# Splitting long VectorE steps, a new placing rule in a planned order, and a top-256 search of two bits a round

## The chip, the cores and the metric

The kernel runs on one core of a Trainium2 chip. A core has engines that run their own instruction lists in order and meet at semaphores: PE (matrix products), DVE (vector work), ACT (activation functions and scaled copies), POOL (here it only issues indirect gathers) and SP (here it only issues plain DMAs). Sixteen DMA engines move data. The metric is device time of one launch in microseconds; lower is better.

## The reference, cut to what matters

One step of a decoder layer for a prompt of 1024 tokens and a sample batch of 8 x 4 tokens (with 2048 cached tokens each). For every token: a sparse attention that keeps the 256 keys with the highest scores of a light indexer, a retention with a carried state, an output projection, and then a feed-forward layer that picks 128 of 16384 single-neuron experts (8 heads x 16) and reads their rows `u` and `v`.

```python
sc = indexer_scores(qi_b, wi_b, ki)                       # (tokens, keys), later keys at -inf
_, sel = lax.top_k(sc, 256)                               # 256 highest scores, ties to the earlier key
# attention over the selected keys, retention, output projection, residual h
s1, s2 = ...                                              # product keys, 128 each
v1, i1 = lax.top_k(s1, 16); v2, i2 = lax.top_k(s2, 16)
sv, si = lax.top_k(v1[..., :, None] + v2[..., None, :], 16)
eid = ...; gate = softmax(sv)
hval = einsum('thkd,td->thk', u_emb[eid], xb)             # 128 dots of 1024 per token
y = einsum('thk,thkd->td', gate * gelu(hval), v_emb[eid]) # 128 weighted rows of 1024 per token
```

## The kernel before

Tokens are worked on in nine tiles: 0 to 7 are 128 prompt tokens each, 8 is the sample (32 tokens). A tile has a *front* (scores, search for the limit of the 256 highest, `mask`, attention with `soften`, retention with `decayed`, `carried`, `retained`) and a *back* (out-projection, `norm`, product keys, `top`, `cand`, `best`, `pick`). The last instruction of `pick` step 7 (line 1736) raises `chosen`: from then on the tile's 128 expert numbers per token are known. The input projection of tiles 6, 7 and 8 (`piece`, line 1015) is done in one pass in the middle of the run.

Expert rows come in through a ring of 8 slots. POOL gathers one row of `u` and `v` for each of 128 tokens into a slot (line 2107, 1 MB in 128 pieces of 8 KB). A *unit* is a pair of slots: DVE makes the dots with the tokens (line 1746), ACT makes from them gelu, coefficient and a diagonal (lines 2008, 2012, 2018), and PE adds the weighted `v` rows into `yacc` (`sums`, line 1216), which frees the slots. A tile of 128 tokens has 64 units, the sample 16. When a tile's last sums are in, ACT copies `yacc` out (`ycopy`) and DVE normalises it (`finish`).

`topk` finds the limit by bisection over 32 bits: in each round ACT counts the scores above a trial value with one pass over all keys (Sign with a running sum, line 2033), DVE reads the count and sets the next bit (lines 1572 and 1573). The sample's pass covers 32 rows of 2080 keys. `mask` then settles ties by a running count and writes the masked scores.

The order is made ahead by a planner, `make_schedule`: each stream is a list of `Step`s with an engine, a cost and a lag; the planner keeps a clock for PE and one for DVE and takes at each point, of the steps that can start within `NEAR` of the first, the one with the earliest due time. Dots (`unit`) and `sums` compete by due times; `seed` and `finish` have the lowest and so go first. All engines issue in this one order, POOL too: a gather of key pages for the sample stands in POOL's list between gathers of expert rows, and waits there for its buffer with all that is behind it.

Of the kernel before, what the change touches and what calls it, by code (L numbers as in the profile page):

```python
# [50 lines left out]
CUTS = 32  # L51
# [133 lines left out]
def freed_later(name):  # L185
# [16 lines left out]
    if kind == "wffn":  # L202
        return ("norm", name[1], 0)
    if kind == "wfin":
        return ("finish", name[1], 0)
# [40 lines left out]
def front_steps(t):  # L246
# [4 lines left out]
    if t < TILES:  # L251
# [22 lines left out]
    else:  # L274
# [33 lines left out]
def back_steps(t):  # L308
# [9 lines left out]
    steps += [Step("norm", t, 0, "D", 7.0, 0, 0.3), Step("pack", t, 0, "", 0, 1, 0.0), Step("nT", t, 0, "P", 3.0, 1, 1.8)]  # L318
# [63 lines left out]
PERIOD, ROW, LATENCY, NEAR = 400.0, 2.62, 3.4, 0.4  # L382
# [4 lines left out]
def make_schedule():  # L387
# [31 lines left out]
    rowed = {}  # L419
# [26 lines left out]
    def candidates():  # L446
        for kind, stream in heads():
# [9 lines left out]
            if what in ("load", "fetch") and t:  # L457
                if t > 1 and not projected:
                    continue
                ready = max(ready, mixed[t - 1], projected[0] if t > 1 else 0.0)  # L460
            if what == "resid":
# [12 lines left out]
        if t in seeded and (t, k) in weighed:  # L474
            yield "P", weighed[t, k] + 1.0, t * PERIOD + PERIOD * k / units(0), "sums"
        t = len(finished)
        if t in kept and (t + 1 in seeded or t == TILES):
            if t in rowed:
                yield "D", rowed[t], -1e8, "finish"
            elif not blocked(("frow", t, 0)):  # L480
                yield "P", kept[t] - 2.0, -1e8, "frow"

    while len(finished) <= TILES:
# [4 lines left out]
        else:  # L488
# [3 lines left out]
            _, start, _, kind = min(near, key=lambda c: c[2])  # L492
            start = max(clock[on], start)
        if kind in ("front", "back", "project"):
# [10 lines left out]
            if what == "keys":  # L505
                keyed[t] = end
            if what == "mixT":
# [35 lines left out]
        else:  # L543
            t = len(finished)
            s.append(("finish", t, 0))
            listed.add(s[-1])
            clock["D"] = finished[t] = start + 5.0
# [3 lines left out]
def build(nc, x_p, x_s, cache_k, cache_v, cache_ik, state_in, pages, w_in, w_out, w_q, sk, uv,  # L551
# [15 lines left out]
    rope_by = [16 * (1 + max(tiles[-1] + 1 - len(EARLY_TILES), 0)) for tiles in PASSES]  # L567
    score_no = {n[1:]: k for k, n in enumerate(n for n in short if n[0] == "score")}
# [11 lines left out]
    with ExitStack() as ctx:  # L580
# [32 lines left out]
        cut = sb("cut", [P, 10])  # L613
# [86 lines left out]
        def compared(t):  # L700
            return (spare[:, 1024:1536].bitcast(BF16)[:, 0:(t + 1) * P] if t < TILES else
# [108 lines left out]
        def _(sp):  # L810
# [48 lines left out]
            for what, t, part in schedule:  # L859
# [116 lines left out]
                elif what == "finish":  # L976
# [414 lines left out]
        def _(dve):  # L1391
# [160 lines left out]
            def topk(t, part):  # L1552
# [3 lines left out]
                count, flag, at = cut[0:R, 0:1], cut[0:R, 1:2].bitcast(I32), cut[0:R, 2:3].bitcast(I32)  # L1556
                sign, least = cut[0:R, 3:4], cut[0:R, 4:5]
                if part == 0:
                    if t == SAMPLE:
                        tt(scs[:, PAST:SL], scs[:, PAST:SL], s32[:, 396:428], ALU.add)  # L1560
                    link(V.memset(cut[0:R, 2:3], 0.0))
                    V.memset(sign, 1.0).then_inc(cut_ready, 1)
                    return
                dve.wait_ge(counted, CUTS * (t - 2) + part)
                if part == 1:
                    link(V.tensor_scalar(sign, count, float(2 * TOPK - 1 - N), 2.0, ALU.is_ge, ALU.mult))
                    link(V.tensor_scalar(sign, sign, -1.0, None, ALU.add))
                    link(V.tensor_scalar(least, sign, float(2 * TOPK - 1 - N), None, ALU.mult))
                    V.memset(cut[0:R, 2:3], -2.0).then_inc(cut_ready, 1)
                    return  # L1570
                bit = CUTS - part
                link(V.tensor_scalar(flag, count, least, float(2 ** bit), ALU.is_lt, ALU.mult))  # L1572
                ins = V.scalar_tensor_tensor(at, flag, 2 ** bit // 2, at, ALU.bitwise_xor, ALU.bitwise_xor)  # L1573
                if bit:
                    ins.then_inc(cut_ready, 1)
                else:
                    link(ins)

            def mask(t, part):
# [5 lines left out]
                else:  # L1585
                    R = rows(t)
                    a = sc[:, 0:(t + 1) * P] if t < TILES else scs
                    low, sign = cut[0:R, 2:3], cut[0:R, 3:4]
                    limit, count, step = cut[0:R, 6:7], cut[0:R, 7:8], cut[0:R, 8:9]
                    link(V.scalar_tensor_tensor(limit, low, -TINIEST, low, ALU.is_le, ALU.mult))  # L1590
                    link(V.tensor_scalar(limit, limit, sign, -1.0, ALU.mult, ALU.mult))
                    link(V.scalar_tensor_tensor(step, limit, ULP, limit, ALU.mult, ALU.add))
                    link(V.tensor_tensor(low, limit, step, ALU.min))
                    link(V.tensor_tensor(limit, limit, step, ALU.max))
                    link(V.tensor_scalar(compared(t), a, limit, 0.0, ALU.is_ge, ALU.add, accum_out=count))
                    link(V.tensor_scalar(step, count, float(TOPK), CHOSEN, ALU.is_lt, ALU.mult))
# [641 lines left out]
```

## Time and profile before

| | |
|---|---|
| median of 3 runs | 3518.82 us (3516.37 to 3525.71) |
| the profiled execution, its own time | 3523.75 us |
| its span, first to last instruction | 3521.9 us |
| PE, DVE, ACT, POOL busy | 2567.4, 2286.3, 1451.4, 1213.9 us |
| bytes moved by DMA | 1279 MB, of which 1128 MB through POOL's queue |
| first gather of expert rows, last dot | 309.5 us, 3508 us |

Busy times are of instructions; waiting for a semaphore is not in them. The span starts with the first instruction; the run's own time is 1.85 us longer.

### The profile page before, as it was taken

How to read it: one execution, taken by the hardware profiler on the slowest of the kernel's cores; microseconds unless marked ns; L12 is line 12 of the kernel's file. 1: busy time of each engine (PE TensorE's matmuls, PEld its weight loads, DVE VectorE, ACT ScalarE, POOL GpSimd, SP SyncE). 2: the span in 40 equal slices, each digit the busy share in tenths (PEclk: the TensorE clock that was granted, in tenths of full speed). 3: DMA queues.
4: the chain of work that ended last, by engine and by line, in shares of the span. 5: the costliest groups of instructions: out<-in, count | busy, mean ns of one | idle time of the engine just before them, and what ended most of it. 6: DMA issues, size and time to landing. Idle time of an engine off the chain costs nothing.

```text
span 3521.9 us, 36322 instructions
## 1 busy us (share of the span) xinstructions
PE 2567.4 (73%) x11039; PEld 1250.4 (36%) x11039; DVE 2286.3 (65%) x6398; ACT 1451.4 (41%) x4069; POOL 1213.9 (34%) x1084
## 2 busy tenths in 40 slices
PE   8994766675787865885799965785786765665757
PEld 7872322231344521341355621441432312222312
DVE  4337788668755588578856687568964468443655
ACT  2222445343622245645622346646622583332222
POOL 0002344344433334233423334334433433343443
PEclk9997878987899977898899997898987877788879
DMA  5644999999999999989999999889899887998998
GB/s 186 229 142 203 394 408 420 412 403 410 415 421 410 405 376 422 379 351 421 356 382 405 395 374 420 320 331 421 349 409 373 335 327 287 367 385 366 362 421 334
DMA packets 207347, 1279.13 MB, mean 363 GB/s; under 512 B 26417, under 2 KB 42449, under 8 KB 65425
## 3 DMA queue, kind: packets, MB, share of 16 engines
q0 software_dynamic: 155520, 1128.34, 78.8%
q1 hardware_dynamic: 51632, 148.47, 11.3%
q8 instruction: 89, 1.46, 0.2%
q14 instruction: 106, 0.86, 0.1%
HBM read 1251.14 MB, written 20.72 MB: 361 GB/s over the span
## 4 chain that ended last, share of the span: by engine, by line
DMA 32%; PE 31%; DVE 19%; ACT 8%; issue 5%; POOL 4%; SPq 0%; DVEq 0%; ACTq 0%; POOLq 0%
DMA weights<-in_uv,eid 28%; PE yacc L1216 11%; PE bank L1015 9%; DVE weights L1746 8%; POOL weights L2107 3%; PE bank L1176 3%; PE bank L1134 2%; ACT diag L2018 2%; ACT spare L2033 1%; ACT coef L2012 1%; PE bank L1071 1%; DVE weights L1679 1%; DVE weights L1402 1%; DVE weights L1675 1%; DMA out_ik_s<-spare 1%
## 5 line engine op out<-in xcount | busy, mean ns | idle before, releaser
L2107 POOL DMA_INDIRECT weights<-in_uv,eid x1056 | 1183.5, 1121 | 2129.7 <-PE yacc L1216 1632.8
L1746 DVE CUSTOM_DVE_ANT_0 weights<-weights,xp 128x1024 f32<-128x1024 f32 x1056 | 1272.6, 1223 | 791.2 <-DMA weights<-in_uv,eid 784.0
L1216 PE MATMUL yacc<-weights,diag 128*64 128x512 f32 (+1 forms) x4224 | 1270.6, 722 | 638.9 <-ACT diag L2018 638.6
L1216 PEld LDWEIGHTS yacc<-weights,diag 128*64 128x64 f32 (+1 forms) x4224 | 303.0, 155 | 1434.0 <-ACT diag L2018 928.2
L2008 ACT ACTIVATE gl<-hv 128x2 f32<-128x2 f32 x528 | 106.9, 202 | 1319.4 <-DVE hv L1746 1318.3
L2018 ACT ACTIVATE diag<-main,coef 128x64 f32<-128x64 f32 x1024 | 300.4, 340 | 31.9 <-PE yacc L1216 15.8
L2033 ACT ACTIVATE spare<-kv,cut 128x384 bf16<-128x384 f32 (+6 forms) x224 | 252.8, 1129 | 61.8 <-DVE cut L1573 44.3
L2012 ACT ACTIVATE coef<-gl,gate 128x1 f32<-128x1 f32 x1056 | 253.4, 287 | 17.3
L1015 PE MATMUL bank<-weights 128*128 128x256 f32 (+1 forms) x896 | 195.1, 377 | 1.1 <-DVE xp L1661 1.0
L1015 PEld LDWEIGHTS bank<-weights 128*128 128x128 f32 x896 | 166.9, 194 | 23.6 <-issue 1.7
L1134 PE MATMUL bank<-weights 128*128 128x512 f32 (+1 forms) x288 | 141.7, 627 | 9.9 <-DMA weights<-in_w_out 9.9
L1176 PEld LDWEIGHTS bank<-weights 128*128 128x128 f32 x1152 | 138.5, 200 | 28.2 <-issue 24.3
L1176 PE MATMUL bank<-weights 128*128 128x128 f32 (+1 forms) x1152 | 143.9, 285 | 4.9 <-ACT weights L1984 3.4
L1015 PE MATMUL bank<-Hb,spare 128*128 128x256 f32 (+3 forms) x520 | 115.7, 373 | 8.6 <-DVE xp L1661 8.6
L1679 DVE FIND_INDEX8 weights<-weights 128x8 uint32<-128x128 f32 (+1 forms) x396 | 108.7, 286 | 0.0
L1572 DVE TENSOR_SCALAR cut<-cut 128x1 int32<-128x1 f32 (+1 forms) x217 | 45.3, 209 | 94.6 <-ACT spare L2033 92.9
L1015 PEld LDWEIGHTS bank<-Hb,spare 128*128 128x128 f32 (+1 forms) x520 | 86.8, 180 | 41.6 <-issue 23.2
L1675 DVE MAX8 weights<-weights 128x8 f32<-128x128 f32 (+1 forms) x396 | 95.7, 282 | 8.6 <-ACT weights L1994 7.7
L1086 PEld LDWEIGHTS bank<-kv,mid 128*128 128x128 f32 x576 | 73.5, 200 | 65.6 <-ACT mid L1955 35.1
L1110 PE MATMUL bank<-kv,spare 128*128 128x512 f32 (+3 forms) x192 | 84.3, 552 | 14.8 <-DVE tiny L1624 13.6
L1086 PE MATMUL bank<-kv,mid 128*128 128x64 f32 x576 | 81.1, 288 | 17.1 <-ACT mid L1955 17.0
L1015 PE MATMUL bank<-ahead,spare 128*128 128x256 f32 (+1 forms) x400 | 91.8, 384 | 1.0 <-DVE xp L1661 1.0
(292 smaller groups left out, 2654.2 us busy)
## 6 DMA issues: line engine op xcount, KB each, us to landing
weights<-in_w_out SPq DMA_DIRECT2D x72, 512.0 KB, 11.1
weights<-in_w_in SPq DMA_DIRECT2D x26, 1024.0 KB, 5.0
weights<-in_uv,eid POOLq DMA_INDIRECT x1056, 12.1
Hb<-h_scratch SPq DMA_DIRECT2D x7, 1700.0 KB, 11.1
Hb<-in_w_in SPq DMA_DIRECT2D x22, 512.0 KB, 15.1
ahead<-in_w_in SPq DMA_DIRECT2D x20, 512.0 KB, 13.1
h_scratch<-spare SPq DMA_DIRECT2D x52, 128.0 KB, 11.1
mid<-in_w_in SPq DMA_DIRECT2D x10, 512.0 KB, 10.5
```

The source lines that it names most:

```text
L1015: mm = nc.tensor.matmul(b[0:R, 0:w], xT[t][:, k, 0:R], rhs[k], start=(k == 0), stop=(k == KC - 1))
L1086: mm = nc.tensor.matmul(o[:, g * HD:(g + 1) * HD], mid[:, m % 2, k * P:(k + 1) * P], vall[:, kt, HD * (g % 2):HD * (g % 2) + HD], start=(k ...
L1134: mm = nc.tensor.matmul(b[0:R, :], mixT[:, k, 0:R], wout_sb[i % 4][:, 512 * (k - k2):512 * (k - k2 + 1)], start=(k == 0), stop=(k == KC - 1))
L1176: mm = nc.tensor.matmul(b[:, (h % 4) * R:(h % 4 + 1) * R], wq_sb[:, k, h * P:(h + 1) * P], nT[:, k, 0:R], start=(k == 0), stop=(k == KC - 1))
L1216: mm = nc.tensor.matmul(yacc[p0:p0 + W, 512 * j:512 * (j + 1)], diag[:, n % 4, 0:W], ring[:, n % RING, D + 512 * j:D + 512 * (j + 1)], sta ...
L1675: ins = V.max(vals[:, half], a)
L1679: ins = V.max_index(idxs[:, half], vals[:, half], a)
L1746: ins = V.tensor_tensor_reduce(u, u, xp[:, t % 2, s % 2 if t < TILES else 0, :], 1.0, 0.0, ALU.mult, ALU.add, hv[:, n % RING:n % RING + 1])
L2012: ins = A.activation(coef[:, c + s:c + s + 1], gl[:, c + s:c + s + 1], ACT.Copy, scale=gates[:, g:g + 1])
L2018: A.activation(diag[:, n % 4, 0:W], select[:, 0:W], ACT.Copy, scale=coef[:, n % RING:n % RING + 1]).then_inc(diag_ready, 1)
L2033: A.activation(compared(t), a, ACT.Sign, bias=cut[0:R, 2:3], scale=cut[0:R, 3:4], accum_out=cut[0:R, 0:1]).then_inc(counted, 1)
L2107: pool.indirect_dma_start(dst, None, table, bass.IndirectOffsetOnAxis(ap=ids, axis=0)).then_inc(s, 16)
```

## The change

Four things. `mask` becomes 4 steps (6 for the sample), `norm` three, `finish` two, each of which the planner may place by itself. In the planner, a unit or sums step that could have started 5 us ago or more is taken before all others; `finish` gets a due time in place of the lowest. The search for the limit has 16 rounds in place of 32: ACT counts at three trial values in each round and DVE sets two bits from the three counts. Costs and lags in the step lists are set anew.

```diff
-CUTS = 32
+CUTS = 16
@@ front_steps
-            steps += [Step("topk", t, k, "D", 0.5, 1 if k else 0, 0.9 + 0.8 * w) for k in range(CUTS + 1)]
-        steps += [Step("mask", t, 0, "D", 1.8 + 6.6 * w if t >= 2 else 0.6, 0, 0.3)]
+            steps += [Step("topk", t, k, "D", 0.8, 1 if k else 0, 1.8 + 2.3 * w) for k in range(CUTS + 1)]
+            steps += [Step("mask", t, k, "D", (1.5, 0.3, 0.1, 0.1)[k] + (1.1, 1.1, 1.7, 3.0)[k] * w, 0, 0.3) for k in range(4)]
...
         for k in range(CUTS + 1):
-            steps += [Step("topk", t, k, "D", 0.5, (3 if 2 <= k % 8 <= 7 else 2) if k else 0, 2.5)]
-            if k < CUTS and k % 8 in (1, 2, 3, 4, 5, 6):
-                steps += [Step("slogits", t, (k // 8, k % 8 - 1), "P", 2.0, 2)]
-        steps += [Step("mask", t, 0, "D", 18.0, 0, 0.3)]
+            steps += [Step("topk", t, k, "D", 0.8, (3 if k > 2 else 1) if k else 0, 6.0)]
+            if 1 <= k <= 12:
+                steps += [Step("slogits", t, ((k - 1) // 3, 2 * ((k - 1) % 3) + j), "P", 2.0, 3) for j in range(2)]
+        steps += [Step("mask", t, k, "D", 3.5 if k != 1 else 2.6, 0, 0.3) for k in range(6)]
@@ back_steps
-    steps += [Step("norm", t, 0, "D", 7.0, 0, 0.3), ...
+    steps += [Step("norm", t, k, "D", (4.4, 1.6, 1.6)[k], 0, 0.3) for k in range(3)]
@@ make_schedule
-        if t in seeded and (t, k) in weighed:
+        if t in seeded and (t, k) in weighed and (k + 1 < units(t) or turned[0] == turned[1]):
             yield "P", weighed[t, k] + 1.0, t * PERIOD + PERIOD * k / units(0), "sums"
         t = len(finished)
-        if t in kept and (t + 1 in seeded or t == TILES):
+        if t in kept and (t + 1 in seeded or t + 1 not in chosen):
             if t in rowed:
                 yield "D", rowed[t], -1e8, "finish"
+            elif t not in scaled:
+                yield "D", kept[t], (t + 1.15) * PERIOD, "finish"
...
             near = [c for c in choice if c[0] == on and max(clock[on], c[1]) <= first[on] + NEAR]
-            _, start, _, kind = min(near, key=lambda c: c[2])
+            late = [c for c in near if c[3] in ("unit", "sums") and clock[on] - c[1] >= OVERDUE]
+            _, start, _, kind = min(late or near, key=lambda c: c[2])
@@ topk (DVE), one round
-                link(V.tensor_scalar(flag, count, least, float(2 ** bit), ALU.is_lt, ALU.mult))
-                ins = V.scalar_tensor_tensor(at, flag, 2 ** bit // 2, at, ALU.bitwise_xor, ALU.bitwise_xor)
+                    link(V.tensor_scalar(scales, counts, least, 0.0, ALU.is_le, ALU.add, accum_out=cut[0:R, 13:14]))
+                    link(V.tensor_scalar(digit, cut[0:R, 13:14], float(4 ** (CUTS - part)), None, ALU.mult))
+                    tt(base, base, digit, ALU.bitwise_xor)
+                if part < CUTS:
+                    V.scalar_tensor_tensor(trial.bitcast(I32), ladder, 2 * (CUTS - part - 1), base.broadcast_to((R, 3)),
+                                           ALU.logical_shift_left, ALU.bitwise_xor).then_inc(cut_ready, 1)
@@ count_above (ACT)
-                    A.activation(compared(t), a, ACT.Sign, bias=cut[0:R, 2:3], scale=cut[0:R, 3:4], accum_out=cut[0:R, 0:1]).then_inc(counted, 1)
+                    for k in range(3):
+                        scale = cut[0:R, 9:10] if part else cut[0:R, 6 + k:7 + k]
+                        if t == SAMPLE and k:
+                            act.wait_ge(counted, CUTS * (t - 2) * 3 + 3 * part + k)
+                        A.activation(compared(t, k), a, ACT.Sign, bias=cut[0:R, 3 + k:4 + k], scale=scale, accum_out=cut[0:R, k:k + 1]).then_inc(counted, 1)
```

What the planner makes of it, read from the order of the built programs. First DVE where tile 4 ends and the experts of tile 5 are chosen. `weights,hv<-weights,xp` is a dot, the instruction that writes `gate` is the one that raises `chosen`, `cut` rows are the search. Before:

```order
L1730 SCALAR_TENSOR_TENSOR weights<-weights 128x128
L1731 CAST eid<-weights 128x128
L1734 TENSOR_REDUCE tiny<-gate 128x8
L1735 RECIPROCAL tiny<-tiny 128x8
L1736 TENSOR_TENSOR gate<-gate,tiny 128x128
L1572 TENSOR_SCALAR cut<-cut 128x1
L1573 SCALAR_TENSOR_TENSOR cut<-cut 128x1
L1746 ISA weights,hv<-weights,xp 128x1024
L1746 ISA hv 128x1
```

Now, from the last dot of tile 4 on:

```order
L1779 ISA weights,hv<-weights,xp 128x1024
L1779 ISA hv 128x1
L1543 SCALAR_TENSOR_TENSOR state<-state,bank 128x128 x4
...
L1527 TENSOR_TENSOR Hb<-Hb 128x512
...
L1416 TENSOR_TENSOR weights<-weights,main 128x2048
L1416 TENSOR_TENSOR weights<-weights 128x2048
...
L1760 TENSOR_REDUCE weights<-weights 128x128
...
L1769 TENSOR_TENSOR gate<-gate,tiny 128x128
```

Before, the choice stands ahead of the last six units of tile 4. Now it comes after the last, behind the state's decay, the retention's norm (ends in line 1527) and three steps of `pick`. Units of the old tile that follow the choice, by the tile chosen:

| tile | 1 | 2 | 3 | 4 | 5 | 6 | 7 | 8 |
|---|---|---|---|---|---|---|---|---|
| before | 11 | 16 | 6 | 6 | 6 | 6 | 7 | 16 |
| now | 9 | 14 | 4 | 3 | 0 | 0 | 18 | 0 |

For tile 6 the rest of `mask` 7, three `soften`s, four full steps of `pick` and its last stand between the last dot of tile 5 and the choice; for tile 8 the eight steps of its `pick`.

Second, DVE in the sample's `mask`. Before, these rows and three more rounds of the last five stand between two dots:

```order
L1595 TENSOR_SCALAR spare,cut<-kv,cut 32x2080
L1596 TENSOR_SCALAR cut<-cut 32x1
L1597 SCALAR_TENSOR_TENSOR cut<-cut 32x1
L1598 TENSOR_SCALAR spare,cut<-kv,cut 32x2080
L1599 TENSOR_SCALAR cut<-cut 32x1
L1605 TENSOR_SCALAR spare<-kv,cut 32x520
L1608 SCALAR_TENSOR_TENSOR spare<-spare 32x520
L1609 SCALAR_TENSOR_TENSOR spare<-spare,cut 32x520
L1610 SCALAR_TENSOR_TENSOR spare<-kv,cut,spare 32x520
L1611 TENSOR_SCALAR kv<-spare 32x520
```

Now:

```order
L1626 TENSOR_SCALAR spare,cut<-kv,cut 32x2080
L1627 TENSOR_SCALAR cut<-cut 32x1
L1779 ISA weights,hv<-weights,xp 128x1024
L1779 ISA hv 128x1
...
L1632 TENSOR_SCALAR spare<-kv,cut 32x520
L1635 SCALAR_TENSOR_TENSOR spare<-spare 32x520
L1637 SCALAR_TENSOR_TENSOR spare<-spare,cut 32x520
L1638 SCALAR_TENSOR_TENSOR spare<-kv,cut,spare 32x520
L1639 TENSOR_SCALAR kv<-spare 32x520
```

A unit now stands behind the counts and behind each round. The prompt tiles' masks are spread in the same way, except that of tile 6, which stands whole between two dots, and that of tile 7, three parts of which stand at the boundary above.

Third, ACT in the sample's search. `spare,cut<-kv,cut 32x2080` is a count, `mid` and `spare<-bank` are copies for the key logits, `gl`, `coef` and `diag` are a unit. Before:

```order
L2033 ACTIVATE spare,cut<-kv,cut 32x2080
L2008 ACTIVATE gl<-hv 128x2
L2012 ACTIVATE coef<-gl,gate 128x1 x2
L2018 ACTIVATE diag<-main,coef 128x64 x2
L2070 ACTIVATE mid<-bank 128x512
L2075 ACTIVATE spare<-bank 32x512
```

Now, at the end of the search:

```order
L2072 ACTIVATE spare,cut<-kv,cut 32x2080 x3
L2114 ACTIVATE spare<-bank 32x512
L2043 ACTIVATE gl<-hv 128x2
L2047 ACTIVATE coef<-gl,gate 128x1 x2
L2053 ACTIVATE diag<-main,coef 128x64 x2
L2114 ACTIVATE spare<-bank 32x32
...
L2072 ACTIVATE spare,cut<-kv,cut 32x2080 x9
```

Three counts stand together in place of one, and the last three rounds (nine counts) stand with no unit in between. From the search's first step to its last there are 21 units in either order.

## Rows read from the trace of the kernel before

**Rows 1.** The page's first part: busy us, share, instructions.

```profile
PE 2567.4 (73%) x11039; PEld 1250.4 (36%) x11039; DVE 2286.3 (65%) x6398; ACT 1451.4 (41%) x4069; POOL 1213.9 (34%) x1084
```

**Rows 2.** Stretches: length, engines' busy us, PE clock, DMA share, GB/s.

```profile
309.50:3508.00 3198.50, 2308.63 (x9703) 1030.62 (x9701) 2136.61 (x5709) 1385.99 (x3900) 1213.73 (x1080) 0.86 0.95 384
309.50:659.00 349.50, 239.97 (x986) 100.61 (x985) 251.61 (x673) 165.21 (x484) 146.68 (x128) 0.84 1.00 409
...
2579.00:3044.00 465.00, 311.11 (x1363) 129.15 (x1363) 276.38 (x724) 203.40 (x487) 167.04 (x148) 0.82 0.86 345
800.00:870.00 70.00, 39.29 (x106) 8.51 (x106) 58.03 (x199) 22.62 (x80) 29.93 (x27) 0.75 1.01 421
```

**Rows 3.** Waits of POOL: total us, times, longest.

```profile
POOL weights L2107 <- PE yacc L1216: 1632.8, 439, 29.2
...
POOL kv L2107 <- PE bank L1329: 48.8, 4, 15.6
```

**Rows 4.** A stretch with the norm of tile 1, columns as in rows 2.

```profile
400.00:416.00 16.00, 8.89 (x42) 3.38 (x40) 15.14 (x43) 7.80 (x27) 5.62 (x6) 0.71 0.86 318
```

**Rows 5.** Nine stretches of low DMA, columns as in rows 2.

```profile
1410.00:1430.00 20.00, 17.64 (x83) 10.15 (x83) 17.62 (x52) 19.37 (x41) 4.61 (x4) 0.86 0.73 273
1674.00:1684.00 10.00, 9.49 (x41) 4.83 (x42) 9.83 (x35) 9.70 (x21) 1.87 (x2) 0.78 0.50 179
2100.00:2113.00 13.00, 8.91 (x32) 2.40 (x32) 12.72 (x44) 12.23 (x32) 5.58 (x6) 0.80 0.68 246
2204.00:2224.00 20.00, 14.28 (x59) 7.76 (x60) 19.01 (x55) 13.40 (x25) 3.71 (x2) 0.74 0.34 131
2468.00:2490.00 22.00, 17.73 (x88) 10.36 (x90) 21.65 (x71) 18.36 (x35) 4.38 (x4) 0.87 0.55 203
2927.00:2952.00 25.00, 13.04 (x27) 4.33 (x27) 23.82 (x72) 6.29 (x15) 2.90 (x2) 0.58 0.18 66
1512.00:1538.00 26.00, 21.08 (x111) 10.71 (x111) 22.83 (x50) 8.02 (x28) 7.10 (x7) 0.87 0.67 235
1782.00:1793.00 11.00, 11.00 (x50) 6.83 (x49) 6.59 (x25) 2.61 (x8) 1.03 (x1) 1.00 0.48 155
2295.00:2343.00 48.00, 43.57 (x192) 21.90 (x192) 34.77 (x66) 16.66 (x47) 13.27 (x11) 0.95 0.71 258
```

**Rows 6.** Timeline (start, us, what) at the choice of tile 0, then of tile 8.

```profile
304.79 2.29 DVE L1727 TENSOR_REDUCE weights<-weights 128x128 f32<-128x2048 f32 x1
307.11 0.29 DVE L1730 SCALAR_TENSOR_TENSOR weights<-weights 128x128 f32<-128x128 f32 x1
...
308.25 0.29 DVE L1736 TENSOR_TENSOR gate<-gate,tiny 128x128 f32<-128x128 f32 x1
...
309.48 1.08 POOL L2107 DMA_INDIRECT weights<-in_uv,eid  x1 [309.03 <-DVE gate L1736]
...
3341.54 0.69 DVE L1727 TENSOR_REDUCE weights<-weights 128x32 f32<-128x512 f32 x1
```

**Rows 7.** Timeline of DVE: decay and retention of tile 1; mask and soften of tile 7.

```profile
228.54 1.25 DVE L1529 SCALAR_TENSOR_TENSOR state<-state,bank 128x128 f32<-128x128 f32 x4
...
236.60 0.69 DVE L1513 TENSOR_TENSOR Hb<-Hb 128x512 f32<-128x512 f32 x1
...
2459.72 1.28 DVE L1598 TENSOR_SCALAR_CACHE_REDUCE spare<-kv,cut 128x1024 bf16<-128x1024 f32 x1
...
2466.99 0.69 DVE L1611 TENSOR_SCALAR kv<-spare 128x1024 f32<-128x1024 f32 x1
...
2469.06 0.21 DVE L1630 TENSOR_SCALAR nmx<-tiny 128x1 f32<-128x1 f32 x1
```

**Rows 8.** ACT's counts in the sample: group by form; the search's stretch, all engines, then line 2033 alone.

```profile
L2033 ACT ACTIVATE spare<-kv,cut 32x2080 bf16<-32x2080 f32 x32 | 67.7, 2116 | 3.1 <-DVE cut L1573 1.9 <-DVE cut L1569 0.7
...
2773.00:2914.00 141.00, 89.86 (x302) 26.44 (x298) 85.74 (x318) 114.91 (x207) 51.68 (x45) 0.79 0.82 332
...
2773.00:2914.00 141.00, 70.67 (x64) 0.79 0.82 332
```

More of the change, by code:

```diff
@@ L202, in freed_later @@
     if kind == "wffn":
-        return ("norm", name[1], 0)
+        return ("norm", name[1], 2)
     if kind == "wfin":
-        return ("finish", name[1], 0)
+        return ("finish", name[1], 1)
     return None
@@ L460, in candidates @@
                 ready = max(ready, mixed[t - 1], projected[0] if t > 1 else 0.0)
+            if what == "nT" and len(kept) > len(finished):
+                continue
             if what == "resid":
@@ L506, in make_schedule @@
                 keyed[t] = end
+            turned[0] += what == "nT"
+            turned[1] += (what, part) == ("peerq", 3)
             if what == "mixT":
@@ L544, in make_schedule @@
             t = len(finished)
-            s.append(("finish", t, 0))
+            s.append(("finish", t, int(t in scaled)))
             listed.add(s[-1])
-            clock["D"] = finished[t] = start + 5.0
+            if t in scaled:
+                clock["D"] = finished[t] = start + 1.6
+            else:
+                clock["D"] = scaled[t] = start + 4.4
     return s
@@ L975, in _ @@
                             sp.dma_start(xp[NS * q:NS * (q + 1), t % 2, 0, :], xp[0:NS, t % 2, 0, :]).then_inc(packed, 16)
-                elif what == "finish":
+                elif what == "finish" and part:
                     copied(sp, ("wfin", t, 1))
@@ L1563, in topk @@
                     return
-                dve.wait_ge(counted, CUTS * (t - 2) + part)
+                dve.wait_ge(counted, 3 * (CUTS * (t - 2) + part))
                 if part == 1:
-                    link(V.tensor_scalar(sign, count, float(2 * TOPK - 1 - N), 2.0, ALU.is_ge, ALU.mult))
+                    link(V.tensor_scalar(sign, counts[:, 0:1], most, 2.0, ALU.is_gt, ALU.mult))
+                    link(V.tensor_scalar(counts[:, 1:2], counts[:, 1:2], most, 2.0, ALU.is_le, ALU.mult))
+                    link(V.tensor_scalar(counts[:, 2:3], counts[:, 2:3], -most, 2.0, ALU.is_le, ALU.mult))
+                    tt(cut[0:R, 11:12], counts[:, 1:2], counts[:, 2:3], ALU.add)
@@ L1602, in mask @@
                     tied, ties = (S[:, 0:N], S[:, 1024:1024 + N]) if t < TILES else (spare[0:NS, 768:768 + w], spare[0:NS, 1288:1288 + w])
-                    for c in range(0, N, w):
-                        x = a[:, c:c + w]
+                    if part == 0:
+                        link(V.scalar_tensor_tensor(limit, low, TINIEST, low, ALU.is_ge, ALU.mult))
+                        link(V.tensor_scalar(limit, limit, sign, -1.0, ALU.mult, ALU.mult))
+                        link(V.scalar_tensor_tensor(step, limit, ULP, limit, ALU.mult, ALU.add))
+                        link(V.tensor_tensor(low, limit, step, ALU.min))
+                        link(V.tensor_tensor(limit, limit, step, ALU.max))
+                        link(V.tensor_scalar(compared(t), a, limit, 0.0, ALU.is_ge, ALU.add, accum_out=count))
+                        link(V.tensor_scalar(step, count, float(TOPK), CHOSEN, ALU.is_lt, ALU.mult))
+                        link(V.scalar_tensor_tensor(limit, limit, step, low, ALU.add, ALU.max))
+                        return
+                    if part == 1:
+                        link(V.tensor_scalar(compared(t), a, limit, 0.0, ALU.is_gt, ALU.add, accum_out=count))
+                        link(V.tensor_scalar(count, count, -1.0, float(TOPK), ALU.mult, ALU.add))
+                        return
+                    c = w * (part - 2) if t == SAMPLE else 0
+                    x = a[:, c:c + w]
+                    if t == SAMPLE or part == 2:
                         link(V.tensor_scalar(tied, x, limit, None, ALU.is_equal))
```

92 lines of the change are left out of this document (47 added, 45 removed).

## Prediction

> **What bounds the kernel now.** The page's first part shows no full engine: PE is busy for 73% of the span, DVE 65%, ACT 41%, POOL 34% [rows 1]. So I went to the DMA stage by stage. From the first gather (309.5 us) to the last dot (3508 us) the DMA share is 0.95 at a mean of 384 GB/s; a stretch in which nothing disturbs the gathers runs at 421 GB/s with a share of 1.01 [rows 2]. I take 422 as full. The stage thus contains 3198.5 x (1 - 384/422) = 288 us in which no bytes move; the other 2910 us are bytes, and the change removes none of them. The kernel is bound by how well the gather queue is kept fed, and I count everything in **lost DMA time**, length x (1 - GB/s / 422).
>
> The reader is to see how unevenly the loss lies. Tile 0 loses 349.5 x (1 - 409/422) = 11 us, tile 6 loses 465 x (1 - 345/422) = 85 us [rows 2]. The waits say why: POOL can issue a gather only when the sums of eight rows earlier have freed a slot (1632.8 us of waiting in all), and for four key pages it waits another 48.8 us with every gather of rows queued behind it [rows 3]. A row costs about 2.5 us of DMA (1.05 MB at 422 GB/s), so eight slots are some 20 us of cover: a blockage of DVE or PE costs nothing until it eats the cover left by landing, dot, ACT's three steps and sums. A seven-microsecond norm shows the size: the loss around it is 16 x (1 - 318/422) = 4 us [rows 4]. Longer ones pay almost in full.
>
> **What is taken away.** Nine stretches hold the loss that the change can reach [rows 5]. The first six are long DVE steps between two dots (masks, alone or with a finish): 20 x (1 - 273/422) = 7, then 6, 5, 14, 11 and 21 us, together 64. The largest, 2927 to 2952 at 66 GB/s, is the sample tile's mask, one block of some 21 us. After the change its parts are 3.5 us each with dots between them, less than the norm above. One mask (tile 6) still stands whole between two dots, about 8 us, so I leave 4 of the 64: **-60 us** (bounds -45, if each place keeps a norm's 3 or so, and -64).
>
> The other three are stretches in which out-projection, scoring and norm, or twelve pieces of the third pass, crowd PE and DVE at once: 11, 7 and 19 us, together 37 [rows 5]. The rule that takes overdue dots and sums first thins them out in the plan, but the work itself stays inside the same tile: **-24 us**, about two thirds (bounds 0 and -37).
>
> **What is added: three dry boundaries.** Gathers of tile t+1 cannot start before its experts are chosen. Before, six to sixteen pairs of the old tile are still to come at that instruction on DVE. In the new order none is left for tiles 5, 6 and 8: everything between the last dot and the choice is time in which no gather is outstanding. Its price is read at tile 0, where the same restart is bare: the choice ends at 308.54, the gather issues at 309.48 [rows 6], and I allow half a microsecond for its first bytes. With the last row's own dot (1.2 us) a boundary costs the DVE work in between plus 2.7.
> Tile 5: the state decay and the three parts of the retention norm, 228.54 to 237.29 = 8.8 us in one run at tile 1 [rows 7]; three selection steps of 2.29; the last step 307.11 to 308.54 = 1.4; two rounds of the search, some 1.8 (eleven small instructions at 0.1 to 0.2). Sum 18.9, with the restart 22.
> Tile 6: the rest of mask 7, 2459.72 to 2467.68 = 8.0; three softens, each 2467.68 to 2469.27 = 1.6 [rows 7]; four selection steps of 2.29 and the last 1.4. Sum 23, with the restart 26.
> Tile 8 has two heads: six steps of 0.7 [rows 6] and about 2.5 of small ones, 7, with the restart 10; but its top and best (8 us) stand between the dots just ahead and may be uncovered: I take 15.
> Together **+63 us**. Bounds: 53 if tile 8's block is covered and a part overlaps landing rows; 85 if softens and retention wait for PE there.
>
> **The search.** A prompt tile had 32 counts, one after the other; now 16 rounds of three. Rounds halve, passes go from 32 to 48. For prompt tiles the search was never the limit: rounds lie between dots, and the plan puts one dot pair to a round of 4 to 5 us against 5 us of DMA. I book 0 (bounds 0 and +10, if rounds of tiles 2 and 7 outlast their rows).
> The sample tile is different. Its pass is 32x2080 and takes 2.12 us [rows 8]. In its search, 2773 to 2914, ACT is busy for 114.9 of 141 us, 70.7 of them counts: 2.21 a pass [rows 8]. Sixteen more passes make 35 more: 150. The 26 us in which ACT was idle are round trips to DVE; with half the rounds I keep 13. So 163 us, with the same 21 dot pairs inside: **+22 us** (bounds +9, no round trip left, and +35, all of them left).
> By occupancy this would be free: the Trainium skill, Perfetto Trace Analysis, Identifying the Most-Contended Engine, says to look for the engine with the highest occupancy and to improve that one, and ACT's 41% is far from it. By that the term is 0 and the sum 22 lower. The trace does not agree for this stage, where ACT is 81% busy; the same page, under Optimization Strategy, says that the contended engine may change from regime to regime, and this is such a regime.
>
> At the start one rotation now stands between norm and pack of tile 0: **+1 us** on the way to the first gather.
>
> **Sum.** -60 - 24 + 63 + 22 + 1 = +2. The profiled execution took 3523.75 us, 1.9 outside the span; 3526 then, and as it stood 4.9 above the median of the runs, **3521 us**: no change that a measurement tells (below 0.3%, 11 us, either way). Gains and losses of eighty microseconds cancel.
>
> **Rivals.**
> A, *the rule reaches the small losses too* (faster). 288 - 64 - 37 leaves 187 us outside my nine stretches, 30 of them in the sample search. Sums that free slots are what POOL waits for most [rows 3], and they are what the rule moves forward. If a third of the other 157 goes, 52 us: 3470. Against: tile 0, which has little beside its rows, loses 11 us anyhow, nine such tiles make 95, and the waits for pages keep their place in POOL's queue.
> B, *the dry boundaries are longer* (slower). Place: DVE between the last dot of tiles 4, 5, 7 and the choice of the next experts. Each microsecond there counts in full. It decides from 72 us on (63 plus the 9 that are missing to +0.3%); with 12 us of waits for PE in each of the two long ones and all of tile 8's block it is 94: 3552. For: softens follow an attend that must first turn the probabilities. Against: PE has nothing else in front of it there.
> C, *the sample search holds everything back* (slower). At the end of it three rounds stand in ACT's queue without a dot in between, nine passes of 2.21 and their round trips, some 23 us, longer than the ring. If that runs dry for 10 us and no round trip is saved (+13): 3544.
> D, *ACT has room* (faster). The 35 us of added passes fit into the 26 us in which ACT idles now [rows 8] and into rounds that no longer pause; the search then costs nothing: 3521 - 22 = 3499. This is also what the rule on occupancy gives. Against: units and key copies share that queue, and 115 + 35 is more than the 141 us that there are.
>
> **Chances.** Forecast (3498 to 3543) 0.38, A 0.27, D 0.06, B 0.17, C 0.12. Faster by over 0.3% takes A, D and 0.06 of the forecast's lower end, 0.39; slower takes B, C and 0.07 of its upper end, 0.36; the rest, 0.25, is the same. The range reaches to A below and past B above, where the bounds of several terms can add up: 3465 to 3575; the forecast's own is 3498 to 3543.
>
> **What would show it.** In the changed profile: (1) around the sample mask the DMA runs above 380 GB/s; (2) three stretches of 15 to 30 us near the starts of tiles 5, 6 and 8 with DMA at zero, POOL's wait there ended by DVE's gate instruction, which before happened once, at the start; (3) the sample search lasts 155 to 176 us at under 300 GB/s; (4) ACT busy for some 130 to 150 us more over the span, DVE and PE as before; (5) the loss in tiles 3 to 5 outside the boundaries falls by half. The prediction is wrong if a boundary stays covered (the dots of the old tile are then late, and DVE waits for nothing at them), if the small losses move, or if prompt searches hold up dots.

## The result, and the profile after

The changed kernel takes 3563.43 us (median of 4 runs, 3560.69 to 3567.11), the kernel before 3521.09 in the same comparison: a ratio of 1.0121, 95% interval 1.0103 to 1.0139, some 42 us slower. The profiled execution took 3567.11 us, 43.4 more than that of before.

The first part of its page, against [rows 1]: ACT is busy for 122 us more, the other engines are within 25.

```profile
PE 2591.0 (73%) x11039; PEld 1260.8 (35%) x11039; DVE 2297.6 (64%) x6518; ACT 1573.4 (44%) x4299; POOL 1218.8 (34%) x1084
```

Stretches of the changed kernel, columns as in [rows 2]: the whole gather stage, tiles 3 to 5 with the starts of tiles 5 and 6, then the standstill at the starts of tiles 5, 6 and 8, the sample's search, its end, the sample's mask, and what follows it.

```profile
312.10:3550.60 3238.50, 2331.00 (x9703) 1039.97 (x9701) 2147.85 (x5829) 1507.61 (x4128) 1218.52 (x1080) 0.85 0.94 380
1393.00:2583.00 1190.00, 900.62 (x3836) 422.60 (x3837) 860.69 (x2444) 627.34 (x1657) 434.69 (x385) 0.87 0.93 377
...
2168.00:2194.00 26.00, 11.58 (x58) 6.10 (x56) 24.14 (x66) 12.47 (x27) 0.61 (x1) 0.84 0.00 1
2554.50:2583.50 29.00, 22.02 (x67) 10.56 (x68) 27.98 (x45) 9.65 (x19) 0.62 (x1) 0.76 0.00 0
3452.00:3464.50 12.50, 7.71 (x23) 2.57 (x24) 11.85 (x28) 4.94 (x14) 0.94 (x2) 0.72 0.00 0
2873.00:3039.00 166.00, 84.41 (x272) 24.40 (x272) 66.31 (x168) 147.88 (x234) 47.22 (x47) 0.75 0.80 319
3039.00:3047.00 8.00, 5.31 (x10) 1.60 (x11) 7.40 (x17) 2.36 (x9) 1.87 (x2) 0.50 0.14 19
3047.00:3083.00 36.00, 24.88 (x57) 6.99 (x57) 31.33 (x56) 7.62 (x30) 14.01 (x10) 0.69 0.86 338
3083.00:3098.00 15.00, 10.79 (x51) 6.15 (x48) 11.60 (x36) 10.45 (x24) 2.59 (x3) 0.75 0.16 46
```

The stage is 40 us longer (3238.5 against 3198.5) with the same bytes, so the lost DMA time went up by 40. The starts of tiles 5, 6 and 8 are dry, as forecast: almost no bytes move for 26, 29 and 12.5 us. DVE's gate instruction now ends four of POOL's waits, where it ended one before (first the waits, then the first of the three new ones, 32.7 us, in POOL's timeline):

```profile
POOL weights L2146 <- PE yacc L1230: 1542.5, 434, 21.6
POOL weights L2146 <- DVE gate L1769: 400.6, 4, 311.6
```
```profile
2159.76 0.94 POOL L2146 DMA_INDIRECT weights<-in_uv,eid  x1 [0.30 <-issue]
2193.39 0.94 POOL L2146 DMA_INDIRECT weights<-in_uv,eid  x1 [32.69 <-DVE gate L1769]
```

Where the time lies, as lost DMA time (the prediction's formula, on the bytes of each stretch of the two traces; first gather to last dot). The dry starts are counted in the stretches from 2160 to 2200, 2545 to 2590 and 3445 to 3470 us, so the last rows of the old tile, which come in below the full rate, are in them too. From the landing of the old tile's last row to the first bytes of the new one it is 26, 29 and 15 us, 70 in all.

| stretch | before | after |
|---|---|---|
| tiles 0 to 2 | 36 | 34 |
| tiles 3 to 5, without the dry starts | 121 | 66 |
| dry starts of tiles 5, 6, 8 | 0 | 29 + 34 + 17 = 80 |
| tile 6 up to the sample's search | 21 | 29 |
| the sample's search | 30 | 41 |
| behind it, up to the last page of values | 47 | 46 |
| the rest, without the dry start of tile 8 | 29 | 29 |
| sum | 284 | 325 |

### The profile page after: what moved, and what is told of

It reads as the page before. It is cut to its first block, busy times and chain, and to the rows that moved or that the text cites. A ratio compares the mean times of both kernels' runs of the same rounds, so it can differ in the third digit from the quotient of the medians.

```text
span 3565.0 us, 36684 instructions
## 1 busy us (share of the span) xinstructions
PE 2591.0 (73%) x11039; PEld 1260.8 (35%) x11039; DVE 2297.6 (64%) x6518; ACT 1573.4 (44%) x4299; POOL 1218.8 (34%) x1084
## 4 chain that ended last, share of the span: by engine, by line
DMA 33%; PE 30%; DVE 18%; ACT 10%; issue 5%; POOL 3%; SPq 0%; DVEq 0%; ACTq 0%; POOLq 0%
DMA weights<-in_uv,eid 29%; PE yacc L1230 11%; PE bank L1029 9%; DVE weights L1779 7%; ACT spare L2072 3%; POOL weights L2146 3%; PE bank L1190 3%; DMA weights<-in_w_out 2%; ACT diag L2053 2%; DVE weights L1416 2%; PE bank L1148 1%; ACT coef L2047 1%; DVE weights L1712 1%; DVE weights L1708 1%; PE bank L1100 1%
## 5 line engine op out<-in xcount | busy, mean ns | idle before, releaser
L2072 ACT ACTIVATE spare<-kv,cut 128x384 bf16<-128x384 f32 (+6 forms) x336 | 377.7, 1125 | 19.9 <-DVE cut L1598 15.8
L1190 PEld LDWEIGHTS bank<-weights 128*128 128x128 f32 x1152 | 143.6, 206 | 20.1 <-issue 15.5
L1190 PE MATMUL bank<-weights 128*128 128x128 f32 (+1 forms) x1152 | 147.9, 290 | 1.9 <-ACT weights L2019 1.1
L1148 PEld LDWEIGHTS bank<-weights 128*128 128x128 f32 (+1 forms) x288 | 53.1, 197 | 108.9 <-issue 107.4
L1779 DVE DVE_READ_ACCUMULATOR2_ANT hv<- 128x1 f32 x1056 | 86.3, 82 | 0.0
```

The costliest lines, as they stand in the source:

```text
L1148: mm = nc.tensor.matmul(b[0:R, :], mixT[:, k, 0:R], wout_sb[i % 4][:, 512 * (k - k2):512 * (k - k2 + 1)], start=(k == 0), stop=(k == KC - 1))
L1190: mm = nc.tensor.matmul(b[:, (h % 4) * R:(h % 4 + 1) * R], wq_sb[:, k, h * P:(h + 1) * P], nT[:, k, 0:R], start=(k == 0), stop=(k == KC - 1))
L1779: ins = V.tensor_tensor_reduce(u, u, xp[:, t % 2, s % 2 if t < TILES else 0, :], 1.0, 0.0, ALU.mult, ALU.add, hv[:, n % RING:n % RING + 1])
L2072: A.activation(compared(t, k), a, ACT.Sign, bias=cut[0:R, 3 + k:4 + k], scale=scale, accum_out=cut[0:R, k:k + 1]).then_inc(counted, 1)
```

## The experiments

"Rule" is the new placing rule for overdue dots and sums (5 us in the change), "one count" the old search. Ratios are to the kernel before, with the 95% interval; the last two columns are lost DMA time in us from each profile. e4 changes only how much the counts read and is told in the text alone.

| kernel | rule | steps | prompt / sample search | ratio | tiles 3 to 5 and starts of 5, 6 | sample search |
|---|---|---|---|---|---|---|
| before | no | whole | one / one | 1 | 121 | 30 |
| e12 | no | split | one / one | 0.9989 (0.9978, 1.0001) | 112 | 24 |
| e11 | no | split | three / one | 1.0010 (0.9998, 1.0022) | 122 | 22 |
| e1 | no | split | three / three | 1.0066 (1.0048, 1.0084) | 122 | 34 |
| e3 | 5 us | whole | one / one | 1.0168 (1.0149, 1.0187) | 152 | 16 |
| e6 | 5 us | split | three / one | 1.0014 (1.0001, 1.0026) | 127 | 11 |
| change | 5 us | split | three / three | 1.0121 (1.0103, 1.0139) | 128 | 41 |
| e2 | 8 us | split | three / three | 1.0040 (1.0024, 1.0055) | 111 | 50 |
| e9 | 8 us | split | three / one | 1.0015 (1.0004, 1.0027) | 107 | 42 |
| e10 | 8 us | split | three / three, room | 0.9984 (0.9971, 0.9997) | 112 | 31 |
| e5 | 5 us, suspended | split | three / three | 1.0125 (1.0111, 1.0140) | 130 | 44 |
| e7 | 5 us, suspended | split | three / one | 1.0041 (1.0028, 1.0054) | 123 | 20 |
| e8 | 5 us, suspended | whole | one / one | 1.0098 (1.0084, 1.0113) | 134 | 13 |

My first theory was that the three dry starts are the loss, with the sample's search as the rival.

**e1, rule off.**
```diff
-PERIOD, ROW, LATENCY, NEAR, OVERDUE = 400.0, 2.62, 3.4, 0.4, 5.0
+PERIOD, ROW, LATENCY, NEAR, OVERDUE = 400.0, 2.62, 3.4, 0.4, 1e9
```


> The changed kernel with the rule for overdue dots and sums switched off (its threshold of 5 us set out of reach); steps split and searched as in the change. In this order 11, 14, 6, 6, 7, 6, 7 and 16 units of the old tile follow the choice of tiles 1 to 8, so no boundary should run dry. Theory (the three dry boundaries, 28 + 34 + 17 = 79 us of lost DMA time, are what made the change slower, and the rule gives some 20 to 40 us elsewhere): 3563 - 79 + 20..40 = 3504 to 3524 us, POOL waits for DVE's gate instruction once. Rival (the three counts of the search are what costs, boundaries hide in other waits): 3550 to 3563 us. Rival (the rule gives nothing elsewhere): 3484 to 3500 us.

3545.84 us. No start is dry, yet only 18 of the 80 us come back, and tiles 3 to 5 lose 122 again. A new hole, a stretch in which hardly any bytes move, stands behind the sample's search; these are its row and POOL's timeline in e1:

```profile
2946.00:2991.00 45.00, 17.92 (x45) 8.16 (x47) 37.66 (x78) 17.63 (x29) 0.00 (x0) 0.54 0.00 1
```
```profile
2936.78 0.94 POOL L2146 DMA_INDIRECT weights<-in_uv,eid  x1 [0.30 <-issue]
2991.22 1.33 POOL L2146 DMA_INDIRECT spare<-in_cache_v,gi  x1 [53.49 <-PE bank L1377]
```

A page of values stands in POOL's list between gathers of rows and waits 53.5 us, until search, mask and softmax of the sample are through. All rows behind it in the list wait too; DVE has four dots at the head of that stretch and then none for some 33 us. None of the three windows that I gave held the time.

**e2, rule at 8 us** (`OVERDUE` 8.0).

> The changed kernel with the threshold of the rule raised from 5 to 8 us. Units of the old tile behind the choice: 11, 14, 6, 6, 6, 6, 3 and 10. Theory (dry boundaries are the loss): they go, and what the rule gives elsewhere partly stays: 3490 to 3520 us, at or below the kernel with the rule off. Rival (the search costs it): within 15 us of the changed kernel, 3550 to 3563 us.

3536.43 us: 27 less than the change, 16 above my upper bound. The starts are covered, tiles 3 to 5 keep only 10 us of gain, and the search loses more than in any other kernel here, 50 us.

**e3, the rule alone**, on the kernel before.
```diff
+            late = [c for c in near if c[3] in ("unit", "sums") and clock[on] - c[1] >= OVERDUE]
-            _, start, _, kind = min(near, key=lambda c: c[2])
+            _, start, _, kind = min(late or near, key=lambda c: c[2])
```


> The kernel before with the rule for overdue dots and sums alone (5 us), long steps whole, one count a round; the conditions of the change that go with the rule (last sums, turning of the norm, finish) are in it, they leave the order before as it was. Units of the old tile behind the choice: 9, 14, 6, 5, 0, 0, 14 and 0: dry at the same three tiles, and for tile 5 the last selection steps, 16 scored steps and the retention stand there, more than in the change. Theory (boundaries are the loss): three waits of POOL for DVE's gate, 80 to 120 us lost there, 20 to 40 given back elsewhere: 3560 to 3620 us. Rival (the rule alone would be a gain, the split and the search make it dear): 3480 to 3520 us.

3581.61 us, inside the theory's window. POOL waits for the gate, and the start of tile 5 alone runs at 42 GB/s for 61 us (waits and a stretch of e3):

```profile
POOL weights L2113 <- DVE gate L1742: 444.6, 4, 308.2
```
```profile
2163.00:2224.00 61.00, 31.95 (x125) 18.04 (x122) 52.70 (x159) 24.11 (x44) 1.48 (x2) 0.80 0.12 42
```

**e4, two short counts in the sample.**
```diff
+                        n = 16 if t == SAMPLE and k else a.shape[1]
-                        A.activation(compared(t, k), a, ACT.Sign, ...)
+                        A.activation(compared(t, k)[:, 0:n], a[:, 0:n], ACT.Sign, ...)
```


> The changed kernel with the same order, but in the sample tile the second and third count of each round read 16 columns in place of 2080 (so the limit found there is not that of the scores). ACT has 32 x 1.9 = 61 us less to do in the sample search. Theory (there ACT holds the dots back; some 40 us are lost inside the search and 13 at its end): the search shrinks from 166 to 105..115 us, 30 to 45 us gained: 3518 to 3533 us. Rival (ACT's passes lie beside the gathers and the waits for key pages set the loss): gain under 12 us, 3551 us or more.

3533.00 us, 30 less, the upper end of the theory's window. The order of all engines is that of the change, so this gain is from ACT's work alone: 61 us less of it in the search gave half of that back. The search's loss falls from 41 to 14 us, its length from 166 to 134, not to the 105 to 115 expected.

**e5, the rule suspended at the end of a tile.**
```diff
+            late = late if dot[1] < units(dot[0]) - 6 or dot[0] + 1 in chosen else []
```


> The changed kernel with the rule for overdue dots and sums suspended over the last 6 units of a tile as long as the next tile's experts are not chosen. Units of the old tile behind the choice: 9, 14, 6, 6, 6, 6, 18 and 4; the rest of the order stays close to the change. The profiles so far say that the rule takes some 55 us of loss from tiles 3 to 5 and gives them back at the dry boundaries of tiles 5, 6 and 8 (79 us). Theory (loss at a boundary is not bound to the gain inside the tile): the 79 us go, some 10 to 15 come back as units that stand late before the choice: 3495 to 3510 us. Rival (the work put off has to stand somewhere, and with the rule suspended it stands before the last dots instead): no better than with the threshold at 8 us, 3530 to 3545 us.

3565.57 us: nothing, and above the rival's window too. Here my theory fell. The starts are covered by 6, 6 and 4 units, and the hole has moved in front of these units; stretch and timeline of POOL in e5, at tile 4's end:

```profile
2158.00:2190.00 32.00, 10.38 (x40) 6.15 (x42) 30.31 (x69) 10.44 (x26) 1.60 (x2) 0.63 0.11 38
```
```profile
2188.10 1.16 POOL L2147 DMA_INDIRECT weights<-in_uv,eid  x1 [38.85 <-PE yacc L1231]
```

It is the same work (retention, state decay and steps of `pick`; DVE is busy for 30.3 of the 32 us) and POOL now waits 38.9 us for `sums` in place of 32.7 for the gate. What the rule puts off inside the tile has to be done before the choice, in one block, on either side of the last dots.

**e6, one count in the sample.**
```diff
-        for k in range(CUTS + 1):
-            steps += [Step("topk", t, k, "D", 0.8, (3 if k > 2 else 1) if k else 0, 6.0)]
+        for k in range(SCUTS + 1):
+            steps += [Step("topk", t, k, "D", 0.5, (3 if 2 <= k % 8 <= 7 else 2) if k else 0, 2.5)]
```
(with the old code of a round for the sample on DVE and ACT)

> The changed kernel with the sample tile's search as it was before (32 rounds of one count, its costs in the step list too); prompt tiles keep three counts, the dry boundaries stay (units behind the choice: 9, 14, 4, 3, 0, 0, 18, 0). Theory (16 more passes of 2.21 us on ACT hold the dots back): the search shrinks from 166 to some 135 us, 15 to 30 us gained, 3533 to 3548 us. Rival (the loss there is from the waits for key pages and from the order, not from ACT): 3555 to 3565 us.

3526.54 us: 37 less, more than expected, and 0.14% above the kernel before, with the dry starts still there (77 us). Its search, against 166 us at 319 GB/s in the change:

```profile
2871.40:3000.20 128.80, 79.81 (x272) 23.98 (x272) 64.51 (x154) 111.87 (x201) 61.09 (x46) 0.85 0.96 386
```

**e7, e5 and e6 together.**

> Both edits: the rule suspended over a tile's last 6 units until the next tile is chosen, and the sample's search as before. Units behind the choice: 9, 14, 6, 6, 6, 6, 17 and 4. Theory (two separate losses, 79 - 15 at the boundaries and 15 to 30 in the sample search): the sum of the two single gains, 3470 to 3490 us, faster than the kernel before. Rival (one loss turns into the other): 3510 to 3530 us.

3533.16 us, 3 above the rival's window and 7 above e6: suspending the rule costs a little.

**e8, e3 with the rule suspended** (last 8 units).

> The kernel before (long steps whole, one count a round in all tiles) with the rule alone, suspended over the last 8 units of a tile until the next tile is chosen. Units behind the choice: 9, 14, 6, 6, 6, 6, 15 and 4. It tells what splitting is worth once the rule is there. If the split is worth what the prediction booked for it (60 us): 40 to 60 us above the kernel with both edits, 3515 to 3545 us. If the rule does the work and the split nearly nothing, as the loss in tiles 3 to 5 suggests (121 us before, 122 with the rule off, 69 outside the boundaries with the rule alone): within 15 us of it, 3475 to 3500 us.

3553.29 us, above both windows; the difference to e7, 20 us, lies between the two that were expected (within 15, and 40 to 60). e7 has three counts in the prompt tiles as well as the split, so the 20 us are not the split's alone.

**e9, rule at 8 us and one count in the sample.**

> The threshold of the rule at 8 us (no dry boundary: units behind the choice 11, 14, 6, 6, 6, 6, 4, 13) and the sample's search with 32 rounds of one count. With 8 us alone the kernel took 3536 us; one count in the sample gave 37 us in the changed order. Theory (the sample's search is the larger part of the slowing and does not depend on the rule): 3536 - 37 = 3499, 3490 to 3510 us, faster than the kernel before. Rival (the loss moves on to the next place, as it did when the rule was suspended at the end of a tile): 3520 to 3535 us.

3525.68 us, the rival's window: one count gives 11 us here, not 37. In this order only 18 units stand in a search of 140 us, and the search loses 42 us.

**e10, rule at 8 us, three counts, room in the plan.**
```diff
-            steps += [Step("topk", t, k, "D", 0.8, (3 if k > 2 else 1) if k else 0, 6.0)]
+            steps += [Step("topk", t, k, "D", 0.8, (3 if 2 < k <= 13 else 1) if k else 0, 8.0)]
```


> The threshold at 8 us, three counts in the sample too, but the step list gives a round of the sample's search a lag of 8 us in place of 6 and makes the last three rounds wait for one another, so that the planner puts two units behind nearly every round (30 in the search in place of 20) and none of the rounds stands bare. A round takes some 10.4 us, two units 10 us of DMA. Theory A (three counts are dear because too few units were planned beside them): the loss in the search falls from 50 us to under 15, 3490 to 3510 us. Theory B (ACT's passes delay each unit by up to 6.7 us whatever stands there, and the ring does not cover it): loss in the search stays above 30 us, 3525 to 3540 us. The choice of tile 8 has 6 units behind it.

3514.73 us: faster than the change by 49 us and than the kernel before by 0.16% (interval 0.03 to 0.29). 22 of the 49 are against e2, which differs only in this line of the step list. The line mends two things at once, and no run separates them. One is the lag. The other is the dependence: the 3 makes a round wait for the step three places ahead of it in the list, which is the round before as long as two key-logit steps stand between (up to round 13); from round 14 on it is an earlier step, so in the change the planner took the last three rounds for free to follow at once and put no unit between them. The search is longer than in e2 and loses less, 31 us, at the edge of theory B's bound; the time lies between the two windows, so neither theory holds as a whole. Its stretch:

```profile
2798.00:2982.00 184.00, 107.39 (x332) 31.06 (x328) 126.37 (x406) 159.60 (x274) 67.47 (x61) 0.76 0.88 351
```

**e11, rule off and one count in the sample.**

> The rule switched off and the sample's search with one count: what is left of the change are the split steps and the prompt tiles' three counts. Units behind the choice: 11, 14, 6, 6, 7, 6, 7, 16. Theory (split and prompt search bring nothing by themselves: tiles 3 to 5 lose 122 us with the rule off as against 121 before): the time of the kernel before within 10 us, 3510 to 3530 us. Rival (the split brings the 45 to 64 us that the prediction booked, hidden so far behind the sample's search and its wait of 53 us for a page of values): 3460 to 3490 us.

3523.47 us, as the theory has it.

**e12, the split alone** (e11 with one count in the prompt tiles too).

> The split steps alone: the rule switched off and one count a round in all tiles, so that of the change only the parts of mask, norm and finish are left. Units behind the choice 10, 13, 6, 6, 6, 6, 7, 16. With the prompt tiles' three counts beside it the split made 3523 us, 3 above the kernel before. Theory (the parts are placed one behind the other unless the rule puts dots between them, so the split alone brings nothing, and the prompt search nothing either): 3510 to 3530 us. Rival (the split brings 20 us or more and the prompt tiles' three counts lose them again): 3480 to 3503 us.

3519.87 us: no gain that can be told from zero. The timeline of DVE in e12 shows why: in five of the seven masks (tiles 4 to 8) the parts still stand one behind the other. These are the first and last long rows of the sample's mask, and no dot (line 1806 here) stands between them; what follows is the selection of tile 7's experts:

```profile
2912.88 2.37 DVE L1648 TENSOR_SCALAR_CACHE_REDUCE spare<-kv,cut 32x2080 bf16<-32x2080 f32 x1
...
2915.71 2.37 DVE L1653 TENSOR_SCALAR_CACHE_REDUCE spare<-kv,cut 32x2080 bf16<-32x2080 f32 x1
...
2918.29 0.48 DVE L1659 TENSOR_SCALAR spare<-kv,cut 32x520 f32<-32x520 f32 x1
...
2933.74 0.42 DVE L1666 TENSOR_SCALAR kv<-spare 32x520 f32<-32x520 f32 x1
2934.19 0.50 DVE L1735 MAX8 weights<-weights 128x8 f32<-128x136 f32 x2
```

In the change the same mask has ten dots in it; this is where the first stands, in its timeline of DVE:

```profile
3045.95 0.14 DVE L1627 TENSOR_SCALAR cut<-cut 32x1 f32<-32x1 f32 x1
3046.13 1.23 DVE L1779 CUSTOM_DVE_ANT_0 weights<-weights,xp 128x1024 f32<-128x1024 f32 x1
```

## Why the prediction came out as it did

The time, 3563, lies in the range (3465 to 3575), which is 110 us wide, but above the forecast's own (3498 to 3543). The number given, 3521 and so no change, was wrong; slower had a chance of 0.36.

**In short.** With one count in the sample and all else as in the change, the kernel is 0.14% above the kernel before, dry starts and all (e6). So in this order the sample's three counts are what made it slower, 37 of the 42 us, and 30 us come back when ACT's part of them is taken away with the order unchanged (e4). The rule moved loss from inside the tiles to their ends, and the split alone did nothing.

In the prediction's own account, lost DMA time, +2 was booked and +40 measured (the table above). The sample's mask was booked at -21, and the stretch behind the search gained 1. The dry starts cost 80 where 63 were booked, and tile 6 ahead of the search lost 8 more where nothing was booked. Tiles 0 to 5 gained 58 where 63 were booked. On the other side, the lost time of the sample's search rose by 11 where 22 were booked. This account and the runs answer different questions: the account says where time is lost against the kernel before, the runs what each edit costs with the others in place.

Of the signs named ahead, the dry starts (2) and the halved loss in tiles 3 to 5 (5) came, though the start of tile 8 stood for 12.5 us where 15 to 30 were said. The rate around the mask (1) failed; the search (3) had its length but not its rate; ACT's added work (4) was 122 us where 130 to 150 were said.

**Long steps and crowded stretches, -60 and -24.** Tiles 0 to 5 without the dry starts lose 58 us less, near the 63 that were booked for them, and the loss in tiles 3 to 5 fell by nearly half. But the reasons were wrong. I gave 60 to the split and 24 to the rule: the split alone gives nothing that can be told from zero (e12), since the planner sets most of the parts one behind the other, and the rule alone brings tiles 3 to 5 without their dry starts from 121 to some 69 with all steps whole (e3). That the size came out near was luck. With the rule the split may matter: rule, split and prompt search together stand 55 us below the rule alone (e6 against e3), of which some 33 us are shorter dry starts (110 against 77). No run has the rule and the split without the prompt search.

**The sample's mask, -21 of the -60, did not come.** Ten dots stand in it, but the stretches around it run at 19, 338 and 46 GB/s. The 19 is the dry end of the search, rival C's place: three rounds, nine counts, with no unit between, and POOL waits 20.1 us for a slot. From 3030 to 3048 us some 14 us are lost there, so this half of rival C came, while its other half, no round trip saved, did not (the search has the forecast length). The 46 is a page of values in POOL's queue (both from POOL's timeline):

```profile
3044.34 0.93 POOL L2146 DMA_INDIRECT weights<-in_uv,eid  x1 [20.14 <-PE yacc L1230]
...
3094.80 0.94 POOL L2146 DMA_INDIRECT spare<-in_cache_v,gi  x1 [16.84 <-PE bank L1377]
```

The prediction's own test, above 380 GB/s around the mask, failed there.

**Dry starts, +63.** Right in place and cause, too small in size: 29, 34 and 17, where 22, 26 and 15 were booked. The DVE work between the last dot and the choice was right, 18.6 and 23.5 us for tiles 5 and 6, where 18.9 and 23 were booked. The step that was too small is the time from the last row's landing to the end of the old tile's last dot: I allowed one dot, 1.2 us (for tile 8 some 5 more), and it took 6.7, 4.9 and 6.3 us (for tile 5 from 2167.8 to 2174.5 us), since DVE still had other steps and dots to work off. That and the last rows below the full rate, some 10 us in the three, make the rest. 80 us is past the point from which rival B decides (72); the 70 us from landing to first bytes are just short of it. But the runs show that the starts are not a loss of their own: tiles 3 to 5 with the starts of tiles 5 and 6 lose 121 us before, 128 in the change, 122 with the rule off (e1), 130 with the starts covered (e5). At this threshold the rule's gain inside the tiles and the loss at their ends are one quantity, moved. I had booked them as separate terms, and by luck they nearly cancelled in the sum as well.

**The sample's search, +22.** Length right (163 forecast, 166 measured), rate too pessimistic (319 GB/s, under 300 forecast). The step that failed is the comparison: with the rule, one count would have lost 11 us there (e6), not the 30 of [rows 8]'s stretch. So the three counts cost 37 us in the order of the change, some 20 without the rule (e1 against e11) and some 10 at 8 us (e2 against e9). This is the term that was mis-sized, and the one part of the change that costs time clear of the noise in each of these three comparisons. ACT's work in it grew as worked out (counts 105.9 us by the row below, 70.7 before), and e4, which takes that work away, gives 30 us back.

```profile
2873.00:3039.00 166.00, 105.87 (x96) 0.75 0.80 319
```

The rule of the Trainium skill that I weighed against this (Perfetto Trace Analysis, Identifying the Most-Contended Engine) would have left ACT out of account at its 44% of the span. The runs do not agree for this stage: ACT is busy for 147.9 of 166 us there, and e4 and e6 show that its work counts.

**Not foreseen.** Tile 6 ahead of the search loses 8 us more (29 against 21); I have no run on it alone, so the cause is open.

**Prompt searches, 0.** e11 against e12 is 0.2%, some 7 us, within the bound of 10 that I gave; the two intervals just overlap.

**What stays open.** Why three counts cost 37 us in one order and 10 in another is not settled. The loss in a search goes with its length less 5 us, the DMA time of two rows, for each unit planned in it: 24 us for a loss of 11 in e6, 50 for 42 in e9, 61 for 41 in the change, 65 for 50 in e2 (21, 18, 21 and 20 units), and 34 for 31 in e10 (30 units). This is mostly bookkeeping, as the loss is by definition the length less the DMA time of the bytes moved. It says which orders leave DMA unused there, but the units missing in a search stand somewhere else, so it does not fix the total.

**In sum**, by the ratios, one edit added after the other: the split -4 us (not to be told from zero), prompt counts 7, sample counts 20, the rule 19 on top, together 42. The shares of the last two depend on the order in which they are added: with one count in the sample the rule adds nothing (e6 against e11, 0.04%), so only their 39 together are fixed.

## What to carry to other kernels

A hole that a planner's rule closes is a gain only if the work pushed out of it lands under other cover: sum the loss over everything up to the next fixed point (here the choice of the next experts), not over the hole. Splitting a long step does nothing until something places other work between the parts. And an engine for which the planner keeps no clock, such as ACT here, needs its true cost in the step list: the same three counts went from 0.4% above the kernel before (e2) to 0.16% below it (e10) when each round got 8 us in place of 6 and the last rounds their real dependence.

## What was not expected of the hardware

All sixteen DMA engines can stand nearly still behind one transfer that isn't even issued: in e1 the rate is 1 GB/s for 45 us while POOL waits 53.5 us at a single page of values, with the gathers of rows queued behind it.
